# Transformer layer on eight cores: the projection pass's stores issued by GpSimd instead of SyncE

### What is the reference?

```python
u = rms_norm(h, norm_mix_pre[l])
(q_n, kc_n, vc_n, ks_n, vs_n, kw_n, vw_n, g_n,
 q_s, k_s, v_s, gate_a, gate_b) = jnp.split(u @ w_in[l], IN_OFFSETS, axis=-1)
kvr = lambda t_: t_.reshape(b, s, NSA_GROUPS, HEAD_DIM)
kc = compress_kv(kvr(kc_n), cmp_pos_k[l], cmp_w1_k[l], cmp_w2_k[l])
vc = compress_kv(kvr(vc_n), cmp_pos_v[l], cmp_w1_v[l], cmp_w2_v[l])
o_a = nsa_attention(q_n..., kc, vc, kvr(ks_n), kvr(vs_n), kvr(kw_n), kvr(vw_n), ...)
o_b = swa_sink_attention(q_s..., k_s, v_s, ...)
```

### Which lines change?

All stores but the token store move from SyncE's program to GpSimd's: the function `store` now waits and issues on GpSimd. GpSimd calls it for both blocks of a pair, after the ones columns and the converting loads of that pair. SyncE keeps the activation loads, the token stores and reloads, the indicator rows and the constants. Layouts, sizes, buffers and semaphores are the same.

```diff
 def pool():
+    def store(tb):
+        for i in range(2):
+            if last_of(i, tb):
+                use, n0, place = group(i, tb)
+                nn = 32 * place + 32
+                POOL.wait_ge(stg_done, 2 * tb + i + 1)
+                POOL.dma_start(out=(kcnT, vcnT)[i].ap()[:, :, n0:n0 + nn], in_=stg[use % 3][:, :, 0:nn]).then_inc(stg_out[use % 3], 16)
+        if tb % 2 == 1:
+            j = tb // 2
+            b = j % 2
+            POOL.wait_ge(hv_done, 2 * j + 2)
+            POOL.wait_ge(kw_copied, 2 * j + 2)
+            POOL.wait_ge(k2_copied, j + 1)
+            POOL.wait_ge(v0_copied, 2 * tb + 2)
+            POOL.wait_ge(v1_copied, 6 * j + 6)
+            for g in range(2):
+                POOL.dma_start(out=kw_d.ap()[:, j, g, :], in_=kst[b][64 * g:64 * g + 64, :]).then_inc(own_out[b], 16)
+                POOL.dma_start(out=k2_d.ap()[:, j, g, :], in_=k2st[b][64 * g:64 * g + 64, :]).then_inc(own_out[b], 16)
+            POOL.dma_start(out=vw_d.ap()[:, j], in_=vst[b][:]).then_inc(own_out[b], 16)
+            POOL.dma_start(out=v2_d.ap()[:, j], in_=v2st[b][:]).then_inc(own_out[b], 16)
...
             POOL.dma_start(out=nts_d.ap()[:, cut], in_=nt_sel.ap()[:, cut]).then_inc(tab_cast, 16)
+        store(2 * j)
+        store(2 * j + 1)
     POOL.wait_ge(stat_done, 2 * NB)
     POOL.dma_start(out=WQ[1][:], in_=w_Q.ap()[:, 512:1024].rearrange("(kc p) n -> p kc n", p=128)).then_inc(wq_in[1], 16)
...
 def sp():
-    def store(tb):
...
     for tb in range(NB):
...
             SP.dma_start(out=uo_d.ap()[:, :, j * 128:(j + 1) * 128], in_=uT[1][:, :, 384:512]).then_inc(uo_out, 16)
-        if tb:
-            store(tb - 1)
...
-    store(NB - 1)
     for s in range(3):
         SP.wait_ge(stg_out[s], 16 * ((19 - s) // 3))
```

### Where does the old version spend its time?

How to read it: one execution, slowest core, us unless ns; L and a number is a source line. 1 busy time by engine, 2 the same in 40 slices (tenths; PEclk the granted TensorE clock), 3 DMA queues, 4 the chain that set the end, 5 groups by cost and what they waited for, 6 DMA issues and landing times.

```text
span 2750.2 us, 49101 instructions; the slowest of 8 cores (2725.0 to 2750.2 us)
## 1 busy us (share of the span) xinstructions
PE 2602.0 (95%) x16288; PEld 1457.1 (53%) x16288; DVE 948.7 (34%) x2319; ACT 1699.7 (62%) x1892; POOL 87.6 (3%) x183
## 2 busy tenths in 40 slices
PE   7999898977999999999999999999979989999998
PEld 3554454433444444434434343433358868888887
DVE  4766573145543333213223030300014462233222
ACT  4444441135788888898898989899924433333222
POOL 0000000010100000000000000000000000000000
PEclk9999999989999999999999999999989999999999
DMA  8899987845433222202200000000163443011100
GB/s 229 224 239 239 242 222 175 196 73 80 69 57 50 51 49 43 48 15 42 37 9 15 9 15 10 6 5 5 69 226 100 131 138 124 32 40 42 45 16 32
DMA packets 218574, 237.06 MB, mean 86 GB/s; under 512 B 110544, under 2 KB 193616, under 8 KB 209216
## 3 DMA queue, kind: packets, MB, share of 16 engines
q1 hardware_dynamic: 189200, 169.91, 21.9%
q0 software_dynamic: 29056, 63.85, 12.4%
q10 hardware_dynamic: 80, 0.16, 0.0%
HBM read 223.22 MB, written 73.20 MB: 108 GB/s over the span
## 4 chain that ended last, share of the span: by engine, by line
PE 82%; DMA 6%; DVE 5%; SPq 3%; issue 3%; ACT 1%; DVEq 0%; POOL 0%; ACTq 0%; POOLq 0%
PE psS L1010 21%; PE psO L1029 19%; PE pG L1404 5%; PE pZ L1427 4%; PE pU L1427 4%; PE pG L1318 4%; PE psS L1012 3%; DMA xq<-xb 3%; PE pU L1404 3%; PE p_v L599 2%; PE pZ L1343 2%; PE pU L1330 2%; SPq L407 2%; PE p_vcn L570 1%; PE p_st L550 1%
## 5 line engine op out<-in xcount | busy, mean ns | idle before, releaser
L963 ACT ACTIVATE PT<-psS 128x1024 bf16<-128x1024 f32 x1216 | 1169.2, 1012 | 165.5 <-PE psS L1012 139.4
L1010 PE MATMUL psS<-QA,KT 127*128 127x512 bf16 (+1 forms) x2176 | 667.6, 378 | 2.7 <-ACT PT L963 1.6
L1029 PE MATMUL psO<-PT,VAf 128*128 128x512 bf16 x2176 | 648.5, 379 | 7.3 <-DVE OT L1151 6.4
L1151 DVE CAST OT<-psO 65x512 bf16<-65x512 f32 x128 | 87.9, 687 | 809.4 <-PE psO L1029 790.3
L1029 PEld LDWEIGHTS psO<-PT,VAf 128*128 128x128 bf16 x2176 | 211.3, 98 | 270.1 <-issue 16.5
L1010 PEld LDWEIGHTS psS<-QA,KT 127*128 127x128 bf16 (+1 forms) x2176 | 153.3, 96 | 352.7 <-issue 317.8
L498 DVE SCALAR_TENSOR_TENSOR uTw<-xq,gn,rs 128x512 bf16<-128x512 f32 x256 | 172.5, 747 | 131.7 <-ACT rs L463 123.1
L454 ACT ACTIVATE WQ<-xq 128x2048 bf16<-128x2048 f32 x64 | 121.3, 1909 | 118.7 <-DMA xq<-xb 118.6
L1593 DVE TENSOR_TENSOR GH<-yT 128x512 bf16<-128x512 bf16 x128 | 54.2, 424 | 316.4 <-ACT yT L1509 316.4
L1404 PE MATMUL pG<-u,W1m 128*128 128x256 bf16 x1376 | 158.6, 273 | 0.0
L1012 PE MATMUL psS<-uTw,ident 128*128 128x512 bf16 x384 | 148.5, 387 | 0.0
(11 more groups left out here) (221 smaller groups left out, 2882.4 us busy)
## 6 DMA issues: line engine op xcount, KB each, us to landing
xq<-xb SPq DMA_DIRECT2D x64, 1024.0 KB, 11.1
w_d<-w_m POOLq DMA_DIRECT2D x64, 256.0 KB, 4.5
xoE<-xT_own SPq DMA_DIRECT2D x8, 1024.0 KB, 6.3
W1m<-w_d POOLq DMA_DIRECT2D x2, 4096.0 KB, 22.0
ht_d<-xoE SPq DMA_DIRECT2D x8, 1024.0 KB, 5.4
KT<-w_d POOLq DMA_DIRECT2D x2, 4096.0 KB, 13.8
QA<-qn_d SPq DMA_DIRECT2D x88, 64.0 KB, 2.4
xoE<-ht_d SPq DMA_DIRECT2D x5, 1024.0 KB, 5.7
```

Source lines behind the costliest of these rows:

```text
L963: ACT.activation(probs(ps, pi), psS[q % 2][:, 0:ps.width(pi), :].rearrange("p a c -> p (a c)"), AF.Exp).then_inc(exp_done, 1)
L1010: mm = PE.matmul(psS[q % 2][:, h2, :], lhsT, rhs, start=True, stop=not biased)
L1029: mm = PE.matmul(psO[ps.idx % 2][:], v, pr[:, h2 * 512:(h2 + 1) * 512], start=(i == 0), stop=(i == ps.n - 1))
L1151: DVE.tensor_copy(OT[ps.idx % NOT][0:65, :], psO[ps.idx % 2][0:65, :]).then_inc(evacuated, 1)
```

### How fast was the old version?

| | |
|---|---|
| Median of 3 runs | 2753.74 us (2753.06 to 2756.05) |
| Span of the profiled execution, slowest core | 2750.2 us |
| Spans of the eight cores | 2725.0 to 2750.2 us |
| TensorE busy over the span | 2602.0 us (95%) |
| GpSimd busy over the span | 87.6 us (3%) |
| Queue q1 (issued by SyncE), share of 16 engines | 21.9% |
| Queue q0 (issued by GpSimd), share of 16 engines | 12.4% |
| SyncE, issue of the `kw_d` store (L407), share of the chain that ended last | 2% |

### What was expected?

The prediction took the projection pass to be bound almost equally by TensorE and the transfers. Its sum was 2753.7 - 5.5 (body of the pass) - 2.5 (its end), about 2746 us, range 2734 to 2757.

### Did it help?

About level: a run takes 0.29% less time than it did.

The changed kernel takes 2747.24 us (median of 10 runs) against 2753.63 us in the same job; the ratio is 0.9971, 95% interval 0.9961 to 0.9982, which is 8.0 us less. The profiled execution took 2740.89 us; its slowest core spans 2739.3 us, against 2750.2 us before. In some runs of every kernel the cores of one half of the chip (0 to 3, or 4 to 7) show a lower granted clock than in the others and take 1 to 8% longer; the medians include these runs, ratios, intervals and statistics of cores leave them out.

A forecast was written before the change was run, and what follows sets the result against it.

The forecast's parts named there:

- A hold of 9.74 us on SyncE delays the loads behind it: Projection pass: a full queue holds SyncE 9.74 us issuing one small store, against 0.59 for the next; the load follows afterwards.
- No bytes are removed, so only the order and the last few per cent can be won: Projection pass: DMA engines are already 91 to 93% busy, so only part of the last few per cent and order gain.
- A third of the idle TensorE time, 5 to 6 us: Body of the projection pass: of 15 to 20 us TensorE idle, a third is won, 5 to 6 us.
- The end of the pass gives 2.5 us: End of the projection pass: last stores start on GpSimd without waiting for SyncE, beside 4 MB of reloads; 2.5 us gained.
- the second half of the query weights starts later, but is needed only after the barrier: End of the projection pass: this load starts after the stores, some 15 us later, but is needed only after the barrier.
- Later stages are untouched and the barrier carries the gain over: After the projection pass: later stages do not change, and the barrier passes the pass's gain on to them.
- The way to the other side: Projection pass: second queue takes DMA share from loads, GpSimd issues slowly; 16 block pairs lose 8 us, 2762 us; slower 0.13.

### Why was the prediction right, and where it was not?

Forecast were 2746 us and a gain of 8 us; measured were 2747.24 us and 8.0 us (ratio 0.9971, interval 0.9961 to 0.9982). The total was right, its parts were not, and that they add up to it is in part luck: in the two profiles the mean of the cores fell by 2.9 us (and the mean of seven runs of the changed kernel, 2736.7 us, is 0.6 us below the one profile before), and the rest of the metric's gain is a levelling of the cores that the forecast did not have.

**Main cause, as measured.** The stores are gone from SyncE's queue, which carries the activation loads, and the gain is in the body of the projection pass, most of it on the slower core of each pair: the last value matmuls start 7.2 us earlier in the mean of the cores and 15.6 us earlier on the slowest one (428.0 to 412.4 us, one profile each). Before, 30% of the load pairs (the two half loads of a block) took over 15 us from free buffer to landed load, after the change 15%, and on the slowest core 14 of 26 before. With only the large compressed-branch stores moved to GpSimd the ratio was 0.9978, with only the six small stores of a pair of blocks 0.9984, with all of them on ScalarE and five staging buffers instead of three 0.9986: for the slowest core each of these three ways of thinning the loads' queue brings about half of the gain or more. The mean of the cores gained 5.9, 1.3 and 0.1 us in them. So the levelling of the pairs comes with each of them, and a clear gain in the mean of the cores only with the compressed-branch stores in GpSimd's queue. Whether the latter is due to that queue's cheaper handling of short rows is open: on ScalarE the 76 us a core of issues stand beside it, and an extra short-row store cost as much on GpSimd as on SyncE (+5.3 and +5.5 us in the mean of the cores).

**"A hold of 9.74 us on SyncE delays the loads behind it."** The fact is right. The hold began at 255.46 us, and this is the first load behind it (start, us held, line, transfer):

```profile
269.57 0.82 SPq L389 DMA_DIRECT2D xq<-xb  x2
```

VectorE had freed its buffer at 264.5 us, so it went out 5.1 us late; the load at 274.45 us, which the forecast showed beside the hold, was only 0.5 us late. In all, 98 of 205 load pairs were late, by 3.6 us in the mean, and none is now. But lateness alone is not what cost the time. With the stores on GpSimd and every second load held back by an extra wait, 3.4 us in the mean, the ratio stayed at 0.9976. Such loads landed in 8.6 us and made up for it; the late loads of the kernel before had the stores in front of them as well and took 10.4. It may be that late issue and the place behind the stores cost only together, or that only the longest delays cost (up to 8.4 us before, none over 4.6 in that run); no run added either and nothing else, so the mechanism between the emptier queue and the gain stays open.

**"No bytes are removed, so only the order and the last few per cent can be won."** Right as to the bytes (237.06 MB before, 237.05 after; the DMA engines' share in the two stretches was 91 and 92%, not up to 93), and an extra store of 512 KB for each pair of blocks, tried on SyncE, on ScalarE and on GpSimd, bears it out: 7.9 MB more cost 0.4 to 0.6% of the time in whichever of three queues they stood. The Trainium skill, in "DMA: Bandwidth & Descriptors", section "Issuing engines are not separate DMA queues", says that transfers of all issuing engines run on the same 16 DMA engines, so that a second issuer saves only issue time. The runs with the extra store agree in the main: the last value matmuls start at 414.8, 417.5 and 417.1 us.

**"A third of the idle TensorE time, 5 to 6 us."** The term for the body was small against the two profiles: 7.2 us in the mean, 15.6 us on the slowest core. What it left out is that the metric is the loser of a pair. In 65 runs of the kernel before the cores of a pair differ by 14.8 us in the mean, by over 8 us in 242 of 260 pairs, and what one gains the other loses: the correlation of their spans about the run's mean is -0.84, against -0.2 to 0.2 between cores of different pairs. Which of the two loses changes from run to run. With the change the difference is 8.4 us, over 8 us in 10 of 28 pairs. In the two profiles the slower cores of the pairs fell from 2746.1 to 2738.6 us, while the faster ones rose from 2728.6 to 2730.2. The Trainium skill, in "HBM Reference", section "Specifications (TRN2)", says that the two cores of a domain share its bandwidth; the spans here agree with that, though no run used one core of a pair alone.

**"The end of the pass gives 2.5 us."** Missed: 1.1 us. SyncE had been held 8.77 us issuing one compressed-branch store there, and that went away as forecast. But the step "the second half of the query weights starts later, but is needed only after the barrier" failed. The load went out 10.4 us after the start of the last value matmuls instead of 13.2 us before it, 24 us later against the work where 15 were forecast, and although no matmul needed it, GpSimd's drain, with which that engine enters the barrier, stood 10.03 us behind it: on every core the first query matmul starts 1.1 us after this load has landed. Before, the drain had been as long (12.0 to 14.2 us) but over long before SyncE came to the barrier. With the load issued ahead of the last stores the drain took 3.90 us and the barrier came 6.0 us sooner after the last value matmuls; cores 4 to 7, compared over six runs, ended 17 us below the kernel before on the same chip.

**"Later stages are untouched and the barrier carries the gain over."** Only in part. In the profiles the time from the barrier to the end rose from 2299.6 to 2305.0 us in the mean, 3.6 us of it in the last stage, which took 739.9 us before and 741.3 to 745.0 us in every other kernel run here. The one profile before is thin ground, but all eleven profiles give the same picture: the closer together the two cores of a pair enter the last stage, the longer it takes them (correlation -0.86 over 44 pairs; 741.6 us where they are over 10 us apart, 745.8 where under 5). The first 4 MB weight loads of that stage landed in 22.7 us in the mean before and in 25.4 after. That the cores of a pair meet each other at these loads fits both; no run changed only the distance. So a part of what levelling the pair wins is paid back there.

**The way to the other side,** that the second queue takes its share of full engines at once, did not happen: GpSimd's issues took 0.5 to 1.2 us each, and its compressed-branch stores landed in medians of 6.5 to 9.3 us instead of 9.5 to 14.7 (core 6). With ScalarE as the issuer and three staging buffers the kernel did get slower than before (1.0015), but not by that way: the loads were on time and waited for less (23.6 us a core, 81.1 before), while the stores landed later and the copies waited 26.9 us a core for their buffer.

### What carries over to other kernels?

Where loads and bulky stores share a queue and the DMA engines are near full, look at the distribution of "buffer free to load landed" against the slack of the buffers before the holds of the issuing engine: delays of 3.4 us for every second load cost nothing that could be measured here. That distribution is not the time either: the kernel with the fewest slow refills (1 of 211 over 15 us) was slower than the kernel before, by waits that came in elsewhere. A store moved to another queue must land within the slack of its own staging buffer there, and no load that is needed later should be issued last ahead of a barrier by an engine whose drain waits for it. With all cores running, look at the spans in pairs: the slower core of a pair is the metric, and a change can win by evening out what it doesn't save. Compare the mean of the cores as well, or such a gain is taken for saved work.

### What did the runs show of the hardware?

- Cores 0 and 1, 2 and 3, 4 and 5, 6 and 7 trade time: correlation -0.84 in the kernel before (65 runs). It is weaker in the changed kernel (-0.54 in 7 runs), and gone (0.01 in 8 runs) where every second load is held back by an extra wait.
- Two cores of a pair that enter the last stage under 5 us apart take 745.8 us for it, over 10 us apart 741.6 us (13 and 17 pairs).
- A store of 512 KB in rows of 256 bytes was about 2,060 packets in a hardware queue and about 144 in GpSimd's (31,000 and 2,160 for 15 stores), at nearly the same engine time: 38.3, 33.4 and 30.7 us a core more for SyncE, ScalarE and GpSimd.
- GpSimd's drain took 10.03 us behind a weight load that it had just issued, which landed in 9.03 us, and 3.90 us when that load stood ahead of eight other issues.
- TensorE's granted clock from 110 to 345 us was 0.980 of full speed in the mean of the cores before and 0.988 after. On the slowest core before, TensorE stood idle for 3.0, 3.1, 4.7 and 3.2 us from 197.8, 255.7, 282.5 and 337.7 us, and the clock was at its lower level (half) for 6.8 us from 212.5, 3.4 us from 287.6 and 3.4 us from 342.2. So a stall for a load could cost more than its own length, though not each of them did.
